# Issuing an expert's down weights from ScalarE's queue instead of SyncE's

## What was changed

The four down loads of a slot leave SyncE's program. ScalarE's program issues them at the beginning of a slot, behind the copy of the turned hidden block and ahead of everything else, and waits itself for `lo_done` before each. Gate and up loads stay on SyncE. The raw buffers, the sizes and the counts that are waited for stay as they are.

```diff
+        def expert_in(engine, experts, first):
+            return snap(engine, field(engine, experts, first, 2) * PER_GROUP + field(engine, experts, first + 2, 3))
...
             def step(i, plan):
                 experts = word(sp, i, 1)
 
-                own, following = (snap(sp, field(sp, experts, f, 2) * PER_GROUP + field(sp, experts, f + 2, 3))
-                                  for f in (Routed.EXPERT, Routed.FOLLOWING))
+                following = expert_in(sp, experts, Routed.FOLLOWING)
...
-                for k in range(DN):
-                    wait_free(GU + k)
-                    sp.dma_start(raw[:, staging(GU + k)],
-                                 w_down[0, bass.ds(own, 1), k * P:(k + 1) * P, :].rearrange("e p n -> (e p) n")
-                                 ).then_inc(raw_in[staging(GU + k)], 16)
...
         @block.scalar
         def _(act):
+            def load_down(i):
+
+                own = expert_in(act, word(act, i, 1), Routed.EXPERT)
+                for k in range(DN):
+                    if not isinstance(i, int):
+                        act.wait_ge(lo_done, snap(act, split(i - 1, GU + k)))
+                    act.dma_start(raw[:, staging(GU + k)],
+                                  w_down[0, bass.ds(own, 1), k * P:(k + 1) * P, :].rearrange("e p n -> (e p) n")
+                                  ).then_inc(raw_in[staging(GU + k)], 16)
...
                 if not first:
                     turned_hidden(i, had_b, b_before)
+                load_down(i)
                 with act.If(has_b == 1):
```

## The computation

```python
xt = h.reshape(T, D_)                       # T = 2048, D_ = 1024
# top-1 group of 4, then top-2 of the 8 experts in it; gates from a softmax
def expert_block(args):
    xb, e = args                            # the tokens of one expert
    return (jax.nn.silu(xb @ w_gate[e]) * (xb @ w_up[e])) @ w_down[e]
# w_gate, w_up: 32 x 1024 x 512; w_down: 32 x 512 x 1024
out = jnp.zeros((T, D_)).at[tok_sorted].add(y_assign)   # y * gate, added back
```

## Baseline

| | |
|---|---|
| time, median of 3 runs | 2142.53 us (2141.38 to 2142.55) |
| the profiled execution's own time | 2141.41 us |
| its span | 2139.7 us |
| busy: PE, DVE, ACT, POOL | 91%, 57%, 45%, 18% |
| `moe_w_hi` splits on ACT (12 to a slot) | x408, 404.9 us, mean 1052 ns |
| `moe_w_lo` splits on DVE | x408, 472.8 us, mean 1218 ns |
| slots with a block B (`silu_B` waits) | 12 |
| down loads (q1), issue to landing | x136, 512 KB each, 6.7 us |
| gate and up loads (q1), issue to landing | x136 each, 512 KB each, 7.6 and 8.9 us |
| queue q10, which has ScalarE's final stores | 8.39 MB |

### Profiler output for the unedited kernel

How to read it: one execution, slowest core, us unless ns; L and a number is a source line. 1 busy time by engine, 2 the same in 40 slices (tenths; PEclk the granted TensorE clock), 3 DMA queues, 4 the chain that set the end, 5 groups by cost and what they waited for, 6 DMA issues and landing times. The chain is left out here.

```text
span 2139.7 us, 33353 instructions
## 1 busy us (share of the span) xinstructions
PE 1950.3 (91%) x9745; PEld 1625.5 (76%) x9746; DVE 1211.7 (57%) x1582; ACT 952.4 (45%) x1284; POOL 388.6 (18%) x487
## 2 busy tenths in 40 slices
PE   5999999999997896999999945999999999999960
PEld 4788888888876895888888834888888888888850
DVE  3643543543532562344444445779968687887753
ACT  2431331231320452323223314668867676776653
POOL 1230220220210001011111120123213132231212
PEclk9999999999999898999999967999999999999985
DMA  3523323323322542222222227899999899998938
GB/s 123 178 78 136 111 69 128 119 69 118 99 70 96 179 138 86 79 79 79 79 79 79 79 94 259 307 346 371 372 344 351 293 350 346 331 378 297 315 79 329
DMA packets 183497, 401.81 MB, mean 188 GB/s; under 512 B 15690, under 2 KB 95090, under 8 KB 183428
## 3 DMA queue, kind: packets, MB, share of 16 engines
q1 hardware_dynamic: 168196, 349.91, 45.3%
q0 software_dynamic: 12928, 42.59, 7.8%
q10 hardware_dynamic: 2304, 8.39, 1.0%
HBM read 344.45 MB, written 56.39 MB: 187 GB/s over the span
## 5 line engine op out<-in xcount | busy, mean ns | idle before, releaser
L2099 DVE TENSOR_TENSOR moe_w_lo<-moe_raw,moe_w_hi 128x1024 fp32r<-128x1024 f32 x408 | 472.8, 1218 | 52.2 <-ACT moe_w_hi L2006 48.8
L2006 ACT ACTIVATE moe_w_hi<-moe_raw 128x1024 fp32r<-128x1024 f32 x408 | 404.9, 1052 | 66.0 <-PE moe_ps L1900 47.4
L369 ACT ACTIVATE w_hi<-w_raw 128x1024 fp32r<-128x1024 f32 x80 | 84.7, 1060 | 312.3 <-PE mix_ps L111 227.3
L109 PE MATMUL moe_ps<-moe_w_hi,moe_xT_hi_A 128*128 128x512 f32 x544 | 217.1, 399 | 1.7 <-DVE moe_xT_both_B L2131 1.5
L111 PE MATMUL moe_ps<-moe_w_hi,moe_xT_lo_A 128*128 128x512 f32 x544 | 213.6, 393 | 0.0
L110 PE MATMUL moe_ps<-moe_w_lo,moe_xT_hi_A 128*128 128x512 f32 x544 | 213.2, 392 | 0.0
L468 DVE TENSOR_TENSOR w_lo<-w_raw,w_hi 128x1024 fp32r<-128x1024 f32 x80 | 99.4, 1244 | 185.5 <-ACT w_hi L369 185.3
L109 PE MATMUL mix_ps<-hT_hi,w_hi 128*128 128x512 f32 x512 | 200.6, 392 | 1.0 <-issue 1.0
L110 PE MATMUL mix_ps<-hT_lo,w_hi 128*128 128x512 f32 x512 | 199.3, 389 | 0.0
L111 PE MATMUL mix_ps<-hT_hi,w_lo 128*128 128x512 f32 x512 | 199.2, 389 | 0.0
L109 PEld LDWEIGHTS moe_ps<-moe_w_hi,moe_xT_hi_A 128*128 128x128 f32 x544 | 103.2, 190 | 23.3 <-issue 2.1
(11 more groups left out here) (324 smaller groups left out, 4129.7 us busy)
## 6 DMA issues: line engine op xcount, KB each, us to landing
moe_raw<-in_w_gate_dram SPq DMA_DIRECT2D x136, 512.0 KB, 7.6
moe_raw<-in_w_up_dram SPq DMA_DIRECT2D x136, 512.0 KB, 8.9
moe_raw<-in_w_down_dram SPq DMA_DIRECT2D x136, 512.0 KB, 6.7
w_raw<-in_w_in_dram SPq DMA_DIRECT2D x80, 512.0 KB, 3.9
xin<-in_x_dram SPq DMA_DIRECT2D x16, 512.0 KB, 4.1
xres<-in_x_dram SPq DMA_DIRECT2D x16, 512.0 KB, 3.4
x<-xres SPq DMA_DIRECT2D x16, 512.0 KB, 2.7
xa<-x SPq DMA_DIRECT2D x16, 512.0 KB, 3.9
```

What stands on the lines that cost most here:

```text
L109: pe.matmul(out, ahi, bhi, start=first, stop=False)
L369: act.activation(out, w_raw[:, u % 2], ACT.Copy).then_inc(hi_done, 1)
L2006: act.activation(w_hi[:, u], raw[:, b], ACT.Copy).then_inc(hi_done, 1)
L2099: dve.tensor_tensor(w_lo[:, u], raw[:, b], f32(w_hi[:, u]), ALU.subtract).then_inc(lo_done, 1)
```

## Expected

TensorE was taken to bound the expert stage. ScalarE's added issues were to cost 0 us on the path, at most a few tenths in a few slots, and later down units 0 to 3 us in all: 2143.5 us, range 2140 to 2152.

## Measured

The edit cost 0.63% of the run time.

The changed kernel takes 2153.85 us (median of 5 runs, 2152.30 to 2160.19) against 2141.38 us (5 runs, 2140.90 to 2142.55): 12.5 us longer, a ratio of 1.0063 with a 95% interval of 1.0047 to 1.0078. The ratio is worked out from all runs, so it need not equal that of the two medians. The kernel is slower, and the time lies above the stated range. The profiled execution took 2155.83 us; some 2 us of what its trace shows beyond the median are this execution's own, and 1.4 us of its difference arose before the expert stage, in code that is the same.

The account below looks back on a forecast made before the run.

Parts of the forecast that it names:

- no change: Whole kernel: time within 0.2% of the kernel before, chance 0.70; faster by over 0.2% had 0.08, slower 0.22.
- Nothing waits for a down load, and the change takes nothing off the path: Expert stage: TensorE is busy 99 to 100% of steady stretches, so freeing SyncE of four issues removes nothing.
- The loads carry the same bytes at nearly the same moment: Down loads: SyncE issued them as VectorE freed the buffers, and ScalarE reaches its new place just after.
- Four issues cost about 1.4 us a slot, at most about 2 us: ScalarE's queue: 0.34 us per issue, four about 1.4 us, at most about 2 with VectorE's last split and register work.
- The cost vanishes in the 12 slots with a block B: Slots with block B: ScalarE stands idle over 8 us right behind the new place, which hides the added issues.
- TensorE's next need comes some 6 us later, against about 3 us of work, so a delay of 1 to 2 us is absorbed, and the sum on the path is 0: The 22 slots without B: next slot's split tokens come in time; 0 us, at most a few tenths in few slots.
- Down units may land a few us later; 0 to 3 us in all: Down loads: two queues share DMA engines 94 to 100% busy, but units are split only at the slot's end.
- The way to slower that was named: The 22 slots without B: held ScalarE hands on next slot's tokens late, about 0.8 us each, 18 us; 2160 us.
- The second queue: Theory 2 of the experiments: a queue beside SyncE's delays landings and gathers on busy DMA engines; no chance of its own.

## Looking back

### Why the prediction was wrong

The forecast was 2143.5 us, range 2140 to 2152 us, with 0.70 for no change; measured were 2153.85 us, 12.5 us over the kernel before (ratio 1.0063, 1.0047 to 1.0078). A slot is one expert's pass through the expert stage; short slots are those that neither have the narrow block B nor follow one that has. The main cause: issuing the down loads at the head of ScalarE's slot holds ScalarE's queue there, so that its splits start 1.4 to 3 us later, and it also issues the loads later. With four small loads issued by ScalarE in that place and the down loads left to SyncE as before, the kernel took 2148.15 us, 4.2 us over; with the down loads left to SyncE but issued at the later moment, 2149.67 us, 5.7 us over; with both, 2153.52 us, 11.9 us over (ratio 1.0049, 1.0032 to 1.0066), most of the loss.

- **Nothing waits for a down load, and the change takes nothing off the path.** Right: TensorE's slots with a block B are as long as before (24.97 us in both traces for the slot that begins at 1355.62 us before), and no gain came from SyncE's free queue. In the changed kernel, though, ScalarE came to wait for down loads, three times and 3.2 us in all, in the run of five short slots.
- **The loads carry the same bytes at nearly the same moment.** The bytes are the same, the moment is not. In the slot that begins at 1402.51 us before, SyncE issued the first down load 0.30 us after the beginning; ScalarE does it at 3.22 us. With only this moment changed the kernel took 2149.67 us.
- **Four issues cost about 1.4 us a slot, at most about 2 us.** Too small. It took the 0.34 us of a row of one issue, but four in a row take 2.06 us or more, 0.57 us from one to the next, and there is 0.4 to 0.5 us more before the next split starts. In slots without B the splits start 1.4 to 3.0 us later, and 4.1 and 5.2 us in two slots where ScalarE had waited for a down load as well. The waits for VectorE that stand with the issues were not it: with the waits alone the kernel took 2140.87 us, 3.1 us under.
- **The cost vanishes in the 12 slots with a block B.** Right, by their unchanged lengths.
- **TensorE's next need comes some 6 us later, against about 3 us of work, so a delay of 1 to 2 us is absorbed, and the sum on the path is 0.** This is the step that failed. The need looked at was the split tokens of the next slot. There is an earlier one, ahead of a slot with a block B: in the middle of its down product TensorE turns the next slot's narrow tokens into the bank that hidden A is made from, so hidden A must be finished, and VectorE makes it behind seven splits that leave it no pause. The slack was 1.1 us (done at 13.97 us of the slot, needed at 15.09), and hidden A came 1.8 us later. The four slots that wait for nothing else grew by 4.0 us in all in the changed kernel and by 3.95 us with the small loads, and by nothing when ScalarE's issues stood one behind each of its first four splits.
- **Down units may land a few us later; 0 to 3 us in all.** The term was mis-sized: the later moment alone cost 5.7 us. In the one run of five short slots the DMA engines were 103% busy in the profile's count already before (378 GB/s from 1468 to 1558 us). When only the moment was changed, the gate and up units behind the down loads landed late there, ScalarE waited for those, and the last slot of the run took 24.28 instead of 18.59 us. The wait of 2.8 us is half of that; the rest goes with the granted clock, 0.52 over the 6 us behind it. In the changed kernel the same slot took 23.11 us, but there the late loads that ScalarE waited for were the down loads (3.2 us), and the hold came on top.
- **The way to slower that was named** (ScalarE hands on late in the 22 slots without B, 0.8 us each, 2160 us) had the right engine and the wrong place. It is not a small cost in every slot without B: 14 of the 22 absorb their delay whole, and eight slots pay 13.2 us: the four above 4.0, the last of the run 4.5, and three that wait for gathered tokens 4.7.

The second queue was the rival, and most of the loss does not need it. With it in place and each issue behind a split the kernel took 2146.14 us (ratio 1.0008, 0.9998 to 1.0017), and without it the hold and the later moment together cost 11.9 of 12.5 us. In the last slot of the run a part for it stays possible: 23.11 and 23.01 us in the two kernels whose ScalarE issues the large loads, 19.61 us with the hold and the later moment but SyncE issuing them. The Trainium skill, page "DMA: Bandwidth & Descriptors", section "Issuing engines are not separate DMA queues", says that DMAs started by different engines run on the same 16 DMA engines and that several issuers save only the sequencer's time. The traces agree with the first: down loads landed in 6.6 us on their own queue and 6.7 us on the shared one.

The part of 4.7 us in the three slots that wait for gathered tokens is read from the traces and was not tried by an edit of its own. ScalarE's hold moves VectorE's row of splits 1.5 to 1.7 us later, GpSimd's small copy, which makes the gather's index, does not end before that row does, and the gather behind it goes out at 5.5 to 5.7 us of the slot instead of 4.0. Halving the gate and up loads of the changed kernel did not shorten these slots (65.58 us against 63.18; 58.52 before). Neither cause alone made these three longer. With only the hold (56.26 us) GpSimd's copy was ready ahead of the row in these slots and slipped through, but in another slot it was caught: it took 5.64 us, and that slot 19.47 instead of 17.74 us; with only the later moment (58.72 us) the row was not late and the gather went out at 4.0 us. The Trainium skill, page "SBUF — State Buffer", section "Who interferes with whom", says that a VectorE instruction with two SBUF inputs contends with a GpSimd instruction that reads SBUF. The trace agrees in kind. The section calls the port pair that the two share an exclusive lock; here the copy lasted through five VectorE instructions, 5.58 us.

Open stays how much of the last slot's 4.5 us belongs to a typical execution of the changed kernel, as there is one trace of each kernel.

### What to carry to other kernels

A DMA issue is not free on a computing engine. Put it behind an instruction that the engine is already running, one at a time, where it overlaps (the cost fell from 12.5 to 2.2 us here, and the 2.2 us are not clear of zero); several in a row, at a place where the engine is behind, hold everything behind them. Before calling a delay absorbed, list every semaphore that its followers' results release, buffer and bank reuse in another engine's program included, and take the shortest slack. And look at the stretch with the fullest DMA engines by itself: there a load's moment of issue can be on the path, through the load itself or through those behind it.

### What was not expected of the hardware

- An issue's row shows 0.34 us, but four in a row take 2.06 us or more on ScalarE's queue:

```profile
1511.07 2.06 ACTq L2002 DMA_DIRECT2D moe_raw<-in_w_down_dram  x4
```

- A stall can cost up to twice itself, though not each does: in the run of five short slots, a wait of 2.8 us made its slot 5.7 us longer where only the moment was changed, while one of 2.0 us in the changed kernel left a slot of 19.93 us, 2.2 us above one without a wait. In the changed kernel a wait of 2.90 us at 1561.64 us is followed by this stage, with a mean granted clock of 0.66 of the full 2.4 GHz, so part of it at the lower level of 1.2 GHz, and the slot is 4.5 us longer:

```profile
1562.00:1567.00 5.00, 5.00 (x21) 3.97 (x19) 5.00 (x6) 3.61 (x5) 2.23 (x1) 0.66 1.02 405
```

- Holding ScalarE by the waits alone, 0.5 to 0.9 us in eleven of the slots without B, made the kernel 3.1 us faster (ratio 0.9985, 0.9976 to 0.9995). The gathers of the three slots went out at 3.99 to 4.00 us as before, but landed in 7.5 to 7.6 us instead of 8.3 to 8.6, and TensorE no longer waited for them. The gate and up loads, which follow ScalarE's splits, were then issued a little later; that this is what cleared the way is argued and not shown.
